# Rows of running sums for the state space model: by DMA through DRAM, or by products on PE

### Which function is being tuned?

```python
log_a = (dt * a).reshape(b, nc, L, G, hg)
a_cum = jnp.cumsum(log_a, axis=2)
causal = jnp.tril(jnp.ones((L, L), dtype=bool))[None, None, :, :, None, None]
seg = a_cum[:, :, :, None] - a_cum[:, :, None, :]
decay = jnp.where(causal, jnp.exp(jnp.where(causal, seg, 0.0)), 0.0)
cb = jnp.einsum("bclgn,bcsgn->bclsg", Cc, Bc)
y_diag = jnp.einsum("bclsg,bclsgh,bcsghp->bclghp", cb, decay, xdt)
...
y_off = jnp.einsum("bclgn,bcghpn,bclgh->bclghp", Cc, states_in, jnp.exp(a_cum))
```

### What was edited?

The rows of running sums leave ACT's queue for a scratch in DRAM (32 rows of 256 floats, 32 KB) when the delta heads are over. ACT then waits for that store and issues, for groups 0 and 1, a load that reads 8 rows to every partition (128 x 2048 floats, 1 MB) into one of two new buffers; the loads for groups 2 and 3 are issued inside the state space stage, once both sides have read the buffer. The products `spread_row` of the state space heads go; DVE's `clamped` and ACT's `ea` read SBUF instead of PSUM, and `ea` waits for the load and the previous group's y, no longer for `clamped`.

```diff
@@ layout
+    k.spread = [m.put(f"ssm_spread{i}", [P, HG * S]) for i in range(2)]
@@ Heads
-        self.ac_p, self.cb_p, self.xt_p, self.y_p = k.banks(4 * side, 2), self.bank(2), self.bank(3), self.bank(1)
+        self.cb_p, self.xt_p, self.y_p = self.bank(2), self.bank(3), self.bank(1)
+        self.ac, self.ac_in = part(k.spread[g % 2]), k.rows_in[g % 2]
@@ pe_ssm
-    for h in range(HN):
-        ins = spread_row(k, b.ac_p[:, h * S:h * S + S], k.hs[:, 2, :], b.h0 + h, SH)
-    ins.then_inc(pe.sem, pe.one(r, "spread"))
@@ new
+def act_rows_out(k, l):
+    k.nc.scalar.wait_ge(k.small_dve.sem, k.small_dve.on(l, "ac"))
+    k.nc.scalar.dma_start(k.io["rows"][l * SH:l * SH + SH, :], k.hs[:, 2, :]).then_inc(k.rows_out, 16)
+
+def act_rows_in(k, l, g):
+    first = l * SH + g * HG
+    k.nc.scalar.wait_ge(k.rows_out, 16 * (l + 1))
+    k.nc.scalar.dma_start(k.spread[g % 2][:, :].rearrange("p (h s) -> p h s", h=HG),
+                          k.io["rows"][first:first + HG, :].unsqueeze(0).to_broadcast([P, HG, S])).then_inc(
+                              k.rows_in[g % 2], 16)
@@ act_ssm
-    nc.scalar.wait_ge(dve.sem, dve.on(r, "clamped"))
-    nc.scalar.activation(per_head(b.cs), per_head(b.ac_p)[:, :, P:S], FN.Exp).then_inc(act.sem, act.one(r, "ea"))
+    nc.scalar.wait_ge(b.ac_in, 16 * (r // 2 + 1))
+    if r:
+        nc.scalar.wait_ge(pe.sem, pe.on(r - 1, "y"))
+    nc.scalar.activation(per_head(b.cs), per_head(b.ac)[:, :, P:S], FN.Exp).then_inc(act.sem, act.one(r, "ea"))
+    nc.scalar.wait_ge(dve.sem, dve.on(r, "clamped"))
     nc.scalar.activation(b.w, b.w, FN.Exp).then_inc(act.sem, act.one(r, "dec"))
+    if side == 1 and g + 2 < SG:
+        for pe, act, dve, pool in k.ssm:
+            nc.scalar.wait_ge(act.sem, act.on(r, "ea"))
+            nc.scalar.wait_ge(dve.sem, dve.on(r, "clamped"))
+        act_rows_in(k, r // SG, g + 2)
@@ dve_ssm
-    nc.vector.wait_ge(pe.sem, pe.on(r, "spread"))
+    nc.vector.wait_ge(b.ac_in, 16 * (r // 2 + 1))
     for h in range(HN):
         for t in range(2):
             o = slice(h * S + t * P, h * S + t * P + P)
-            ins = nc.vector.tensor_scalar(b.w[:, o], b.ac_p[:, o], scol(k, "ac", t, b.h0 + h), 0.0, ALU.subtract,
+            ins = nc.vector.tensor_scalar(b.w[:, o], b.ac[:, o], scol(k, "ac", t, b.h0 + h), 0.0, ALU.subtract,
                                           ALU.min)
@@ act_mixer1, after the delta heads and their meeting
+    act_rows_out(k, l)
+    for g in range(2):
+        act_rows_in(k, l, g)
     act_stream(k, w, f"mix_b{l}")
```

More of the change, by code:

```diff
@@ L203, in __init__ @@
             sem("con2_in"))
+        self.rows_out, self.rows_in = sem("ssm_rows_out"), [sem("ssm_rows0_in"), sem("ssm_rows1_in")]
         self.bias_line_out, self.bias_in, self.stored = sem("bias_line_out"), sem("bias_in"), sem("out_stored")
@@ L223, in __init__ @@
         self.ssm = [tuple(line(f"ssm{side}_{e}", steps) for e, steps in (
-            ("pe", ("spread", "cb", "turned", "state", "y")), ("act", ("ea", "dec", "state")),
+            ("pe", ("cb", "turned", "state", "y")), ("act", ("ea", "dec", "state")),
             ("dve", ("clamped", "xd", "bt", "xe", "cb", "w", "skip", "z")), ("pool", ("cs",)))) for side in range(2)]
@@ L2608 @@
     io = {n: nc.dram_tensor("in_" + n, a.shape, F32, kind="ExternalInput").ap() for n, a in arrays.items()}
+    io["rows"] = nc.dram_tensor("row_scratch", [L * SH, S], F32).ap()
     io["scratch"] = nc.dram_tensor("bias_scratch", [AH, S + P], F32).ap()
```

### What does the profiler show before the change?

One profiled execution on the slowest core, in us unless ns is written; L12 is line 12 of the kernel. 1 busy time (PEld: TensorE's weight loads), 2 busy tenths in 40 slices (PEclk: granted clock), 3 DMA queues, 4 the chain that ended last, 5 costly groups with the idle time before them and its releaser, 6 DMA issues.

```text
span 2898.7 us, 48142 instructions
## 1 busy us (share of the span) xinstructions
PE 2630.1 (91%) x20220; PEld 2520.6 (87%) x20220; DVE 1685.3 (58%) x2562; ACT 1300.2 (45%) x1880; POOL 371.8 (13%) x190
## 2 busy tenths in 40 slices
PE   8999788987999999998889978999896799878998
PEld 8999778975999999997779858999894799866898
DVE  6646544566566566555455674566554576554774
ACT  5446433532454454464225424454432565434663
POOL 0013212410000000032223210000000141000330
PEclk9999889986999999998889879999996899987999
DMA  6664201620556556554005404565450365521553
GB/s 209 184 181 146 84 1 30 182 80 15 182 180 185 182 182 183 180 152 120 1 1 158 133 1 146 180 200 176 150 155 15 110 192 182 146 79 59 153 182 117
DMA packets 391476, 376.37 MB, mean 130 GB/s; under 512 B 24918, under 2 KB 390364, under 8 KB 391260
## 3 DMA queue, kind: packets, MB, share of 16 engines
q1 hardware_dynamic: 390128, 371.71, 42.2%
q10 hardware_dynamic: 1132, 1.58, 0.2%
HBM read 372.14 MB, written 1.06 MB: 129 GB/s over the span
## 4 chain that ended last, share of the span: by engine, by line
PE 83%; DVE 9%; ACT 5%; issue 1%; POOL 0%; DMA 0%; DVEq 0%; ACTq 0%; SPq 0%
PE psum L657 22%; PE psum L658 22%; PE psum L659 22%; PE psum L1121 4%; PE psum L1112 3%; DVE w_lo L520 1%; ACT w_hi L511 1%; PE psum L1584 1%; PE psum L1126 1%; DVE psum L896 1%; PE psum L2195 1%; PE psum L2169 1%; ACT scores L2208 1%; PE psum L2174 1%; PE psum L1188 0%
## 5 line engine op out<-in xcount | busy, mean ns | idle before, releaser
L657 PE MATMUL psum<-x_hi,w_hi 128*128 128x256 f32 (+1 forms) x3936 | 1131.6, 288 | 63.1 <-DVE x_lo L725 27.3
L658 PE MATMUL psum<-x_lo,w_hi 128*128 128x256 f32 (+1 forms) x3936 | 1125.0, 286 | 0.0
L659 PE MATMUL psum<-x_hi,w_lo 128*128 128x256 f32 (+1 forms) x3936 | 1124.4, 286 | 0.0
L520 DVE TENSOR_TENSOR w_lo<-raw,w_hi 128x1024 fp32r<-128x1024 f32 (+1 forms) x602 | 718.3, 1200 | 668.9 <-ACT w_hi L511 667.9
L511 ACT CAST w_hi<-raw 128x1024 fp32r<-128x1024 f32 (+1 forms) x720 | 723.4, 1023 | 416.9 <-PE psum L659 395.4
L657 PEld LDWEIGHTS psum<-x_hi,w_hi 128*128 128x128 f32 (+1 forms) x3936 | 765.7, 195 | 71.9 <-issue 31.3
L658 PEld LDWEIGHTS psum<-x_lo,w_hi 128*128 128x128 f32 (+1 forms) x3936 | 766.1, 195 | 1.0
L659 PEld LDWEIGHTS psum<-x_hi,w_lo 128*128 128x128 f32 (+1 forms) x3936 | 765.4, 194 | 0.5
L520 POOL TENSOR_TENSOR w_lo<-raw,w_hi 128x1024 fp32r<-128x1024 f32 x118 | 289.1, 2450 | 2026.2 <-ACT w_hi L511 2026.2
L657 PE MATMUL psum<-hid_hi,w_hi 128*128 128x256 f32 x1056 | 299.0, 283 | 0.5 <-DVE hid_lo L2369 0.5
L658 PE MATMUL psum<-hid_lo,w_hi 128*128 128x256 f32 x1056 | 298.8, 283 | 0.0
(11 more groups left out here) (324 smaller groups left out, 3426.5 us busy)
## 6 DMA issues: line engine op xcount, KB each, us to landing
raw<-in_w_in SPq DMA_DIRECT2D x448, 256.0 KB, 3.0
raw<-in_ffn_w_in SPq DMA_DIRECT2D x352, 256.0 KB, 3.3
raw<-in_ffn_w_out SPq DMA_DIRECT2D x176, 256.0 KB, 3.2
raw<-in_w_up SPq DMA_DIRECT2D x176, 256.0 KB, 3.2
raw<-in_w_down SPq DMA_DIRECT2D x88, 256.0 KB, 3.1
raw<-in_ssm_w_branch SPq DMA_DIRECT2D x64, 256.0 KB, 3.1
raw<-in_dn_w_branch SPq DMA_DIRECT2D x32, 256.0 KB, 2.9
raw<-in_w_out SPq DMA_DIRECT2D x32, 256.0 KB, 3.1
```

The source lines that it names most:

```text
L520: eng.tensor_tensor(k.lo[b % RING][:, 0:n], k.raw[b % RING][:, 0:n], k.hi[b % RING][:, 0:n].bitcast(F32), ALU.subtract).then_inc(k.lo_made ...
L657: nc.tensor.matmul(out, wh, xh, start=start, stop=False, skip_group_check=True)
L658: nc.tensor.matmul(out, wh, xl, start=False, stop=False, skip_group_check=True)
L659: return nc.tensor.matmul(out, wl, xh, start=False, stop=stop, skip_group_check=True)
```

### How long did it take before?

| What | Value |
|---|---|
| median of 3 runs (lowest to highest) | 2904.34 us (2894.88 to 2907.03) |
| the profiled execution: time, span | 2900.02 us, 2898.7 us |
| PE busy | 2630.1 us (91% of the span) |
| DVE busy | 1685.3 us (58%) |
| ACT busy | 1300.2 us (45%) |
| chain that ended last: PE, DVE, ACT | 83%, 9%, 5% |
| mean DMA rate, mean granted clock | 130 GB/s, 0.921 |

### Faster or slower?

Change in run time: -1.0%.

The changed kernel takes 2873.84 us (median of 4 runs, 2869.87 to 2878.42) against 2905.69 us for the kernel before (median of 4 runs, 2894.88 to 2910.6): a ratio of 0.9896, 95% interval 0.9863 to 0.9929.

A forecast was written before the change was run, and what follows sets the result against it. PE bounds the whole kernel, but no engine is full in the state space stage. 2904.3 - 19.5 + 2 x (1.5 + 0.5) gives about 2889 us, 2887 us with quicker SBUF reads; range 2875 to 2900 us, 8 times in 10.

The forecast's parts named there:

- The step that failed: State space stage: of about 80 us of products leaving PE, the path loses only DVE's standstill for them, 19.5 us.
- The waits for the products: State space stage: 12 DVE waits, 19.5 us; 4.61 us before the first group, none before the second, 0.86 and 1.18 third.
- DVE's own work on the rows: State space stage: 2.16 us a side stays on the path; perhaps shorter from SBUF, counted as nothing, yet 2889 became 2887 us.
- PE's clock: State space stage: with less PE work the clock may stay low where the second group had it high, about 1.5 us a layer.
- ACT's wait for the store: Start of mix_b: ACT stands some 3 us until the store lands, delaying its first rounding and POOL's part; should be hidden.
- the loads' share of the DMA engines: Two loads, 2 MB a layer, share DMA engines with weights at about 182 GB/s; 0.5 us a layer allowed.
- 128 products at 629 ns, together 80 us: State space stage: the change takes 128 products off PE, 629 ns at the median, about 80 us, mostly not on the path.

### Why the gain was nearly twice the forecast

**The main cause.** The kernel became about 32 us faster (2905.69 to 2873.84 us, ratio 0.9896, interval 0.9863 to 0.9929), and both state space stages together lost 33.2 us. Two causes share it. The products with the identity that left PE had made DVE wait; that is about 9 us a layer, 18 us in all. And DVE's product `xe` (x times the decay to the chunk's end, both in SBUF), which the change doesn't touch, ran into POOL's product in the kernel before on all 16 sides and took 1.32 to 1.49 us each time; after the change it takes 0.41 to 0.44 us on ten sides and 0.93 to 1.22 us on the other six, and that with its follow-ons is the other 7 us a layer (16.4 less 9, so what else moved is in it).

**The step that failed** is the sentence that what the path loses is the time in which DVE stood still for the products, 19.5 us. It put the rest of DVE's work on the path as unchanged. The path lost the waits, about 18 us, and DVE's busy time fell by 15.5 us besides (1685.3 to 1669.8 us). The second group of a layer shows it without any wait for a product: with the products gone and `xe` short on both sides it took 15.40 us, before 17.52 us. Before, POOL started 0.07 to 0.23 us ahead of `xe` on all eight sides of the first layer, and `xe` at 1.38 us in the mean, beside an operation of the same shape from PSUM at 0.41 us, was a sign in the trace that the forecast passed over. The Trainium skill, in "SBUF — State Buffer", section "Who interferes with whom", says that a DVE instruction with two SBUF inputs contends with a GpSimd (POOL) instruction that reads SBUF, that the port pair they share is an exclusive lock, and that issue order decides who blocks. The traces agree: 1.49 us for `xe` when POOL was first (1.28 us), 1.58 to 1.62 us for POOL when `xe` was first (0.41 us).

**That the collision costs time, without the DMA or the SBUF source,** was shown on the kernel before: with its products and no DMA for rows, POOL's product made to wait for `xe` alone gave `xe` 0.41 us on all sides, 3.6 us off the first layer's stage, and a ratio of 0.9975 (0.9964 to 0.9986). It brought 3.6 and not 7 us: PE's products then held DVE up for 14.2 us in place of 9.7 us, and POOL's later product ran into DVE's next product of two SBUF tiles, 2.24 us against 1.21 us on the second side of each group, 4.1 us of busy time in the stage. So each of the two gains hid part of the other, and their split depends on the order: with the products taken away first `xe` is worth 7 us a layer, with the products still there 3.6 us. With the changed kernel's products issued on PE all the same, the stage took 93.99 us; with the products gone and DVE and ACT reading PSUM in the old order, 87.39 us, where `xe` came out short on half of the sides by itself; the change took 84.90 us, the kernel before 101.29 us.

**The waits for the products** were sized rightly: 19.5 us were read from the trace, and about 18 us of the gain are theirs. With the products alone gone, the first group lost 4.65 us, and the third and fourth, the shorter `xe` taken off, about 2.2 us each.

**DVE's own work on the rows** was said to count for nothing, but the forecast then went from 2889 to 2887 us for it. Those 2 us for both layers came out: 17.3 to 16.2 us in the first layer. The reason for so little was not foreseen: from SBUF eight subtractions take 1.66 us in place of 2.16 us, but on the second side of every group POOL holds them up to 2.3 to 2.4 us.

**PE's clock** was to stay low for the second group's part, at 1.5 us a layer. The loss came in the first group, and in the first layer alone at about that size: the products of y took 5.39 us at a granted clock of 0.50, the lower level, against 4.04 us at 0.69 before. In the second layer they took 4.41 us against 4.02. In return one norm product in each layer came at the higher level for a part (2.88 us against 3.59, and 3.19 against 3.58), and over the first layer's stage the granted clock rose from 0.67 to 0.72. By these rows about 0.6 us are lost in both layers (1.35 + 0.39 - 0.71 - 0.39), where 3 us were charged.

**ACT's wait for the store and the loads' share of the DMA engines** were taken as hidden, with 0.5 us a layer allowed. They were: ACT was 2.4 us late for one rounding (495.04 us against 492.61 us) and back in time for the next, and the stage after began at 614.83 us, 614.86 us before. The allowance wasn't needed.

**128 products at 629 ns, together 80 us** overstated PE's part, though the sum did not use it: records of pipelined products overlap, and their busy time in the first layer was 25.1 us, so 50 us in both; PE's busy time fell by 48.1 us.

**What stays open.** Why POOL won on all sixteen sides before and only on eight once the products alone were gone, is explained in part: in the third and fourth group the recorded gap was 0.21 to 0.23 us before and 0.06 to 0.08 us without the products. But in the second group it is 0.07 us in both kernels, and the records don't resolve which gets in first there. The division into 9 and 7 us is worked out from single groups of one profile, and the clock's part is inside it. No run took the products away and left `xe` long on all sides.

### What carries over to other kernels?

Before a change is sized by the waits that it removes, compare the busy time of the bystanders with what their shape costs elsewhere in the same trace: a DVE operation on two SBUF tiles at three times its usual length, with POOL at work in the same microsecond, can be a hidden wait. Where POOL's result isn't needed soon, one wait that lets the critical DVE operation go first can pay: here it took 0.25% off the kernel before. Look then at what POOL meets next, for the collision can move to another DVE operation on two SBUF tiles, as it did here. And when an experiment undoes one part of a change, look in its trace whether the part that was meant to stay did stay.

### What did the runs show of the hardware that was not expected?

- DVE's `xe` and POOL's product, both on SBUF, whose recorded starts lie 0.03 to 0.08 us apart cost POOL 0.3 us or DVE 1.06 us, and the recorded starts don't tell which: at a gap of 0.07 us, with POOL recorded first, `xe` took 0.41 us on one side and 1.47 us on the next. With `ea` reading SBUF (0.63 us) in place of PSUM (0.60 us) the gap was 0.03 to 0.04 us in the second group, and `xe` went first on both of its sides. Where `xe` went first on a group's second side, POOL's product then ran into DVE's next product of two SBUF tiles, whose first half took 1.95 to 1.96 us against 1.21 us.
- DVE operations that read PSUM were not held up by POOL: the subtraction took 2.14 us with POOL running for 1.26 us of it, and from SBUF 2.42 us against 1.66 us. The Trainium skill's "SBUF — State Buffer", section "Who interferes with whom", says that a DVE instruction with at most one SBUF input, outside its two-port modes, doesn't contend with GpSimd, and that `tensor_scalar` can enter such a mode when its operands meet that mode's conditions. Both readings agree with it.
- A 32 KB store to DRAM landed in 1.5 us, and each load of 8 KB to all 128 partitions (1 MB) in 4.3 to 7.1 us. The two loads of a layer that ran beside the stream of weights (about 180 GB/s) took 4.5 to 7.1 us, the two in the state space stage 4.3 to 5.0 us, and the stream did not slow: in the first layer it was over at the same time as before, and the next stage began at 614.83 us, 614.86 us before.
